# GpSimd multiplies half of the convolution layer norm's pieces; state rows and weights move behind the last block; first and last norm by chunks

### What is the reference?

```python
for layer in range(4):
    if layer % 2 == 0:                      # pooling || spatial gate
        z = rmsnorm(x, g) @ w_in;  a = z[..., :512];  u, v = split(gelu(z[..., 512:]))
        pool = (window_means(a) - a) grouped @ pool_w * scale      # windows 2, 4, 8, 16
        gate = u * (tril(w_s) @ layernorm(v) + b_s)                # chunks of 128 tokens
        x = x + concat(pool, gate) @ w_out
    else:                                   # Conformer convolution
        z = rmsnorm(x, g) @ w_pw1;  glu = z[..., :1024] * sigmoid(z[..., 1024:])
        c = causal_depthwise_conv(glu, width 31) + b
        x = x + silu(layernorm(c)) @ w_pw2
    x = x + square(relu(rmsnorm(x, g) @ w1)) @ w2                  # 1024 -> 4096 -> 1024
y = rmsnorm(x, g_final)
```

### What does the change do?

GpSimd multiplies two of the four pieces of each tile of the convolution's layer norm by the root: pieces 0 and 1 of the first tile, 1 and 3 of the others. The last four chunks of the pointwise weights and the stored state rows are issued after the last convolution block has landed. In the first norm x comes in four transfers, and squares are summed on TensorE chunk by chunk; the v projections run with the chunk in the outer loop. In the first gating layer the norm of the next tile moves behind the u projection, the gate's constant is made right behind the first v projection, and the output and first MLP weights are loaded later. In the last MLP quarter the decode tile goes before tile 3, whose squares are summed as its chunks are added. The diff, cut to its core:

```diff
+    def steps(l):
+        return [(q, ti) for q in range(4) for ti in ((0, 1, 2, 4, 3) if (l, q) == (DEPTH - 1, 3) else range(5))]
...
-                return "y", l, ti - 2
+                return "y", l, (0, 2, 1)[ti - 2]
...
-        for h in range(2):
-            SP.e.dma_start(out=X[:, 4 * h:4 * h + 4, 0:512], in_=xv[:, 4 * h:4 * h + 4, 0:512]).then_inc(*d_x[h].up("x", 16))
+        for h in range(4):
+            SP.e.dma_start(out=X[:, 2 * h:2 * h + 2, 0:512], in_=xv[:, 2 * h:2 * h + 2, 0:512]).then_inc(*d_x[h].up("x", 16))
...
+        conv_landed(SP, l, NB - 1)
...
     def pool_program():
         POOL.wait_ge(*d_x[0].at("x"))
         load_va(0, 0)
+        pool_ws(0)
         load_va(0, 1)
         load_u(0)
-        pool_ws(0)
-        load_out(0)
-        load_w1(0, 0)
...
+            if l == 0 and T < 2:
+                POOL.wait_ge(*d_x[T + 4].at("x"))
+                (load_out(0) if T == 0 else load_w1(0, 0))
...
+    def times_root(eng, l, t, g):
+        eng.wait_ge(*croot.at((l, t)))
+        eng.wait_ge(*cnorm.at((l, t, g, "mean")))
+        eng.e.tensor_tensor(out=two(g, t), in0=two(g, t), in1=by8(rs[t % 2]).unsqueeze(1).to_broadcast([128, 2, 8, 64]),
+                            op=ALU.mult).then_inc(*(proot if eng is POOL else cnorm).up((l, t, g)))
+    def rooted_piece(t, g):
+        return proot if g in ((1, 3) if t else (0, 1)) else cnorm
...
-        conv_landed(POOL, l, NB - 9)
-        POOL.e.dma_start(out=pw2[:, 4:6, :], in_=pw2_v[:, 4:6, :]).then_inc(*d_pw2[1].up(l, 16))
         conv_landed(POOL, l, NB - 1)
-        POOL.e.dma_start(out=pw2[:, 6:8, :], in_=pw2_v[:, 6:8, :]).then_inc(*d_pw2[2].up(l, 16))
+        for j in (1, 2):
+            POOL.e.dma_start(out=pw2[:, 2 * j + 2:2 * j + 4, :], in_=pw2_v[:, 2 * j + 2:2 * j + 4, :]).then_inc(*d_pw2[j].up(l, 16))
+        for t in range(4):
+            for g in (1, 3) if t else (0, 1):
+                times_root(POOL, l, t, g)
...
+    def pe_square_sum(key, b, k, made):
+        PE.wait_ge(*squared.at(key + ("chunk", made)))
+        ins = PE.e.matmul(psum[:, b, :], lhsT=ones_b[:], rhs=norm_dst(key)[:, k, :], start=(k == 0), stop=(k == 7),
+                          skip_group_check=True)
+        if k == 7:
+            ins.then_inc(*ssum.up(key))
...
-        outer(3, 4)
-        if l == DEPTH - 1:
-            pe_norm(("y", l, 3))
-            pe_norm(("y", l, 4))
...
+                if last and o > 1:
+                    pe_square_sum(("y", l, 3), nb, o - 2, o - 2)
+            if last:
+                for k in (6, 7):
+                    pe_square_sum(("y", l, 3), nb, k, k)
...
-            PE.wait_ge(*normed.at(("a", l, T, 7)))
             PE.wait_ge(*d_w[VA][0].at((l, "va")))
             m = min(t.n, 128)
-            for k2 in range(t.n // 128 or 1):
-                b = pe_take(("v", l, T, k2), vgelu, (l, T, k2))
-                mm8(psum[:m, b, :], lambda k: Av[:, k, t.x0 + k2 * 128:t.x0 + k2 * 128 + m],
-                    lambda k: w_v[:, k, :]).then_inc(*vacc.up((l, T, k2)))
-            PE.wait_ge(*d_w[VA][1].at((l, "va")))
-            four(aacc, "a", acopied, T, w_a, T > 0)
-            if T < 4:
-                for key in AB_NORMS[l][T]:
-                    pe_norm(key)
-                if T:
-                    proj(T - 1)
-            PE.wait_ge(*d_w[U][0].at((l, "u")))
-            four(uacc, "u", ugelu, T, w_u)
+            parts = range(t.n // 128 or 1)
+            vb = [pe_take(("v", l, T, k2), vgelu, (l, T, k2)) for k2 in parts]
+            for k in range(8):
+                PE.wait_ge(*normed.at(("a", l, T, k)))
+                for k2 in parts:
+                    ins = PE.e.matmul(psum[:m, vb[k2], :], lhsT=Av[:, k, t.x0 + k2 * 128:t.x0 + k2 * 128 + m],
+                                      rhs=w_v[:, k, :], start=(k == 0), stop=(k == 7), skip_group_check=True)
+                    if k == 7:
+                        ins.then_inc(*vacc.up((l, T, k2)))
             if T == 0:
                 PE.wait_ge(*ready.at(("ws", l)))
                 b = pe_take(("rs", l), ready, ("cst", l))
                 PE.e.matmul(psum[:, b, :], lhsT=ones_b[:], rhs=wmT.rearrange("p h t -> p (h t)"), start=True, stop=True
                             ).then_inc(*rsum.up(l))
+            if T == 1 and l == 0:
+                pe_ab_gate(0, 0)
+            PE.wait_ge(*d_w[VA][1].at((l, "va")))
+            four(aacc, "a", acopied, T, w_a, T > 0)
             if T < 4:
+                if l or T > 1:
+                    for key in AB_NORMS[l][T]:
+                        pe_norm(key)
+                if T:
+                    proj(T - 1, (), AB_NORMS[l][T] if (l, T) == (0, 1) else ())
+            PE.wait_ge(*d_w[U][0].at((l, "u")))
+            four(uacc, "u", ugelu, T, w_u)
+            if l == 0 and T == 0:
+                pe_norm(AB_NORMS[0][0][0])
+            elif T < 4:
...
+        ACT.e.activation(out=warm[:], in_=eps_t[:], func=AF.Square).then_inc(*warmed.up("start"))
+        for h in range(4):
+            ACT.wait_ge(*d_x[h].at("x"))
+            ACT.e.activation(out=norm_dst(("a", 0, 0))[:, 2 * h:2 * h + 2, :], in_=X[:, 2 * h:2 * h + 2, 0:512], func=AF.Square
+                             ).then_inc(*squared.up(("a", 0, 0, "chunk", 2 * h + 1)))
...
+            act_squares(("y", l, 4), 0)
+            for c in range(8):
+                ACT.wait_ge(*xnew.at(("o", l, 3, 3, c)))
+                ACT.e.activation(out=norm_dst(("y", l, 3))[:, c, :], in_=X[:, c, TILES[3].x0:SEQ], func=AF.Square
+                                 ).then_inc(*squared.up(("y", l, 3, "chunk", c)))
+                if c == 6:
+                    act_root(("y", l, 4))
+            act_root(("y", l, 3))
...
+            late = l == 0 and T < 2
...
+            if late:
+                for key in keys:
+                    if T == 0:
+                        act_squares(key, 0)
+                        act_squares(key, 1)
+                    act_root(key)
+                gelu_u(T)
...
+        conv_landed(ACT, l, NB - 9)
+        squares(6, (0, 1))
+        preload(AF.Ln, [(l, "ln")] + [(l - 2, "silu") if l > 1 else "start"])
+        conv_landed(ACT, l, NB - 1)
+        squares(7, (0, 1))
...
+                DVE.wait_ge(*rsum.at(l))
+                DVE.wait_ge(*d_abp.at(l))
+                for hd in range(4):
+                    DVE.e.scalar_tensor_tensor(out=Cst[:, hd, :], in0=psum[:, banks.of["rs", l], 128 * hd:128 * hd + 128],
+                                               scalar=pc(PC_GLB + 4 * i + hd), in1=Cst[:, hd, :], op0=ALU.mult, op1=ALU.add
+                                               ).then_inc(*ready.up(("cst", l, hd) if hd < 3 else ("cst", l)))
...
+        for g in (2, 3):
+            times_root(DVE, l, 0, g)
+        for g in range(3):
             minus_mean(1, g)
-            if g % 2:
-                add(0, g - 1)
-                add(0, g)
+        add(0, 0)
+        add(0, 1)
+        minus_mean(1, 3)
+        add(0, 2)
+        add(0, 3)
         sample_in(1)
-        for g in range(4):
-            times_root(1, g)
-            if g < 3:
-                copies(g, (2, 3))
-            add(0, g + 4)
+        for g in (0, 2):
+            times_root(DVE, l, 1, g)
+            copies(g // 2, (2, 3))
+            add(0, 4 + g)
+            add(0, 5 + g)
```

More of the change, by code:

```diff
@@ L147, in write_program @@
     d_const, d_blk = signal("d_const"), signal("d_blk")
-    d_x = [signal("d_x%d" % i) for i in range(6)]
+    d_x = [signal("d_x%d" % i) for i in range(8)]
     d_abp, d_ws, d_hist, d_st, d_gv, d_old = (signal(n) for n in ("d_abp", "d_ws", "d_hist", "d_st", "d_gv", "d_old"))
@@ L302, in write_program @@
             big_norms += [("c", l, 2), ("c", l, 3), ("f", l, 0), ("f", l, 1)]
-        big_norms += [ffn_norm(l, q, ti) for q in range(4) for ti in range(5) if ffn_norm(l, q, ti)]
+        big_norms += [ffn_norm(l, q, ti) for q, ti in steps(l) if ffn_norm(l, q, ti)]
     big_norms += [("y", 3, 3)]
@@ L644, in mm8, with pe_project @@
         return ins
-    def pe_project(acc, key, w, ti):
+    def pe_project(acc, key, w, ti, norms=()):
         t = TILES[ti]
         for o in range(8):
+            if o == 4:
+                for norm in norms:
+                    pe_norm(norm)
             if ti < 4 or o == 0:
@@ L686, in outer @@
                 if key and o == 5:
+                    if last:
+                        banks.n = nb + 7
                     pe_norm(key)
@@ L694, in outer @@
                     ins.then_inc(*oacc.up(point))
[L696 to L704, removed]
-        outer(3, 4)
-        if l == DEPTH - 1:
-            pe_norm(("y", l, 3))
-            pe_norm(("y", l, 4))
+                if last and o > 1:
+                    pe_square_sum(("y", l, 3), nb, o - 2, o - 2)
+            if last:
+                for k in (6, 7):
+                    pe_square_sum(("y", l, 3), nb, k, k)
+        seq = steps(l)
+        for n, (q, ti) in enumerate(seq):
+            hidden(q, ti)
```

(32 more changed lines are left out.)

154 lines of the change are left out of this document (69 added, 85 removed).

### What does the profiler show before the change?

The page is one execution under the profiler, slowest core; times in us unless marked ns, Lnnn a source line. Parts: engine busy times, 40 slices in busy tenths (PEclk is TensorE's granted clock), DMA queues, the critical chain, the costliest instruction groups (busy, mean ns, idle before and its releaser), DMA issues.

```text
span 2828.6 us, 41899 instructions; the slowest of 8 cores (2824.4 to 2828.6 us)
## 1 busy us (share of the span) xinstructions
PE 2647.9 (94%) x15375; PEld 1274.1 (45%) x15375; DVE 1463.0 (52%) x2298; ACT 842.4 (30%) x1288; POOL 210.4 (7%) x255
## 2 busy tenths in 40 slices
PE   4999999999986899999999999999999688999997
PEld 1444444444462444444444444444445434444443
DVE  3876443444456664344577653344534576544446
ACT  3443211132345521111334322121233554111122
POOL 2320000000010000000033100000002000000000
PEclk8999999999998999999999999999999899999998
DMA  9225303112292713213030713213026826213002
GB/s 194 51 46 88 51 10 60 30 30 18 46 144 39 112 21 60 30 30 47 3 58 8 106 20 60 30 31 60 1 22 106 115 29 95 31 30 60 1 16 108
DMA packets 169734, 148.58 MB, mean 53 GB/s; under 512 B 66784, under 2 KB 134752, under 8 KB 169440
## 3 DMA queue, kind: packets, MB, share of 16 engines
q0 software_dynamic: 87600, 97.36, 23.3%
q1 hardware_dynamic: 81936, 48.55, 9.3%
HBM read 204.11 MB, written 14.15 MB: 77 GB/s over the span
## 4 chain that ended last, share of the span: by engine, by line
PE 83%; DVE 6%; DMA 5%; issue 3%; ACT 2%; SPq 0%; POOL 0%; DVEq 0%; ACTq 0%; POOLq 0%
PE psum L643 78%; DMA ring<-work 3%; PE psum L873 2%; DMA work<-wsTs 1%; PE psum L860 1%; DVE A L1198 1%; DVE A L1189 1%; ACT work L954 1%; PE psum L842 0%; DVE X L1198 0%; PE psum L639 0%; DVE work L1189 0%; DVE ring L1454 0%; DVE X L1215 0%; DVE work L1239 0%
## 5 line engine op out<-in xcount | busy, mean ns | idle before, releaser
L643 PE MATMUL psum<-A,ring 128*128 128x512 bf16 (+1 forms) x6400 | 1175.6, 344 | 13.5 <-DVE A L1198 5.8
L643 PE MATMUL psum<-work,ring 128*128 128x512 bf16 (+1 forms) x6400 | 1156.3, 342 | 2.5 <-DVE work L1198 2.5
L643 PEld LDWEIGHTS psum<-A,ring 128*128 128x128 bf16 x6400 | 542.0, 98 | 625.7 <-issue 35.5
L643 PEld LDWEIGHTS psum<-work,ring 128*128 128x128 bf16 x6400 | 538.8, 98 | 606.5 <-issue 3.4
L954 ACT ACTIVATE work<-psum 128x512 f32<-128x512 f32 x528 | 315.1, 597 | 1425.8 <-PE psum L643 1417.0
L1215 DVE TENSOR_TENSOR X<-psum,X 128x512 f32<-128x512 f32 x660 | 450.7, 689 | 414.9 <-PE psum L643 388.5
L1239 DVE TENSOR_TENSOR work<-psum,work 128x512 bf16<-128x512 f32 x528 | 362.7, 691 | 572.6 <-ACT work L954 572.3
L1198 DVE SCALAR_TENSOR_TENSOR A<-X,pcols_sb,n_rt 128x512 bf16<-128x512 f32 x192 | 139.7, 747 | 9.4 <-ACT n_rt L939 9.4
L461 POOL DMA_DIRECT2D ring<-ffn_w x48 | 42.2, 886 | 1160.7 <-PE psum L643 989.9
L926 ACT ACTIVATE A<-X 128x2048 bf16<-128x2048 f32 (+1 forms) x63 | 109.2, 1760 | 41.2 <-DMA X<-xT 29.9
L1386 DVE TENSOR_TENSOR ring<-psum,work 128x512 bf16<-128x512 f32 x64 | 44.2, 691 | 138.7 <-PE psum L643 117.7
(11 more groups left out here) (120 smaller groups left out, 1042.4 us busy)
## 6 DMA issues: line engine op xcount, KB each, us to landing
ring<-ffn_w POOLq DMA_DIRECT2D x32, 1024.0 KB, 16.2
ring<-ffn_w POOLq DMA_DIRECT2D x16, 2048.0 KB, 20.1
ring<-work SPq DMA_DIRECT2D x128, 128.0 KB, 6.1
ring<-c_w_pw POOLq DMA_DIRECT2D x4, 2048.0 KB, 15.4
yT<-X SPq DMA_DIRECT2D x8, 1024.0 KB, 4.2
ring<-ab_w_in POOLq DMA_DIRECT2D x6, 1024.0 KB, 14.4
X<-xT SPq DMA_DIRECT2D x3, 2048.0 KB, 25.0
A<-ring SPq DMA_DIRECT2D x80, 64.0 KB, 2.6
```

Of the source, the lines that this page charges most:

```text
L643: ins = PE.e.matmul(out, lhsT=lhs(k), rhs=rhs(k), start=(k == 0), stop=(k == 7), skip_group_check=True)
```

### What were the times without the change?

| what | value |
|---|---|
| three timed executions | 2829.35, 3094.63, 3186.87 us (median 3094.63) |
| profiled execution, its own time | 2829.65 us |
| its span, slowest core (core 7) | 2828.6 us |
| spans of the 8 cores | 2824.4 to 2828.6 us |
| mean granted clock of TensorE, by core | 0.976 to 0.978 |
| TensorE matmul busy | 2647.9 us, 94% |
| VectorE busy | 1463.0 us, 52% |
| ScalarE busy | 842.4 us, 30% |
| GpSimd busy | 210.4 us, 7% |
| chain that ended last | PE 83%, DVE 6%, DMA 5%, issue 3%, ACT 2% |

### What did the forecast say?

TensorE, busy for 94% of the span, was taken to bound the kernel, so only its idle stretches could be won. From 2829.4 us, 14 + 10 + 5 + 7 = 36 us gave 2793 us, 80% range 2776 to 2814.

### Faster or slower?

The edit saved 0.67% of the run time.

The changed kernel takes 2856.75 us in the median of seven executions (2809.64 to 3197.24), beside 2832.02 us (2828.91 to 3271.97) for the kernel before on the same chips. The ratio is 0.9933 with a 95% interval from 0.9919 to 0.9947: 0.67% less, which on 2829 us is 19 us, 15 to 23. The profiled execution took 2815.03 us, with spans of 2802.8 to 2814.0 us and clocks of 0.979 to 0.982.

A forecast was written before the change was run, and what follows sets the result against it.

The forecast's parts named there:

- Start: Start of the program: first projection some 5 us earlier, u projection ahead of the second tile's norm, fewer competing weights; 14 us.
- Convolution layers: Two convolution layers: GpSimd's early start, one piece less behind the first sums, freed last landing, earlier table load; 10 us.
- the piece less behind the first sums: In each convolution layer's norm: one piece less behind the first sums is worth about 1 us.
- the landing of the last block and the earlier table load: In each convolution layer: last block's landing, freed of state rows and weights, with the earlier table load; about 2 us.
- Third layer: Third layer: TensorE's 6.0 us wait on the gate's constant table goes, the constant made right behind the first projection; 5 us.
- End: Last norm: its 7.43 us wait for squares and sums shrinks, big tile last, squares summed as pieces come; 7 us.
- The way to slower: GpSimd and VectorE slow one another, 5 us GpSimd pieces delay SiLUs, output weights stall: 2850 us; slower by over 2%: 0.04.

### Why was the prediction half right?

The prediction was 2793 us, 36 us less than before, from four terms: start 14, convolution layers 10, third layer 5, end 7. Measured are 19 us (15 to 23). It had the direction right and twice the size. The 19 us, taken off the 2829.4 us that it started from, give 2810 us, near the upper edge of its range of 2776 to 2814; the plain median of the seven executions, 2856.75 us, lies outside it.

The main cause of the measured outcome: TensorE is busy for 94% of the span, and the change won only where it shortened the path to TensorE's next work without putting other work into VectorE's order in front of it. That was so in the two convolution layers, 5.5 and 6.5 us, 12.0 of a total of 17.8 us in the profiled execution. Elsewhere most of what the removed wait had cost came back a few microseconds later, as waits on weights at the start and as waits on VectorE at the start, in the third layer and at the end.

- **Start, 14 us predicted, 2.6 measured: the term that failed most.** Its steps: a first projection 5 us earlier, fewer weights beside the transfer of x, and the 10.87 us wait for the second tile's norm filled by the u projection. The first projection came 3.1 us earlier and no more. The second tile's x landed no sooner (41.7 us, mean of the cores, in both kernels), while the second load of the first layer's weights landed at 34.5 us and not at 30.8, so that the projection behind the first one, which had not waited, now waited 4.27 us for them (on the slowest core). The second tile's first projection did come 9.4 us earlier (58.0 us against 67.4, mean of the cores). What the prediction did not follow is the tile after: ScalarE took its squares at 78.46 us, though its x had landed at about 57 us, and VectorE stood idle for 5.91 us in front of them. With the squares alone moved to 57.83 us, the stretch to the second gate fell by a further 6.5 us (102.7 to 96.2) and the mean span from 2808.7 to 2804.1 us.
- **Convolution layers, 10 us predicted, 12.0 measured: near in size, in part by luck.** For the two layers the prediction had 6 us for GpSimd and for the piece less behind the first sums, and 4 us for the landing of the last block and the earlier table load. From that landing to the first product behind SiLU the kernel took 11.32 us before, 9.05 us after and 10.81 us with all multiplications put back on VectorE: 3.5 us for GpSimd and 1.0 us for the table load over both layers. With the loads and state rows put back the two layers lost 5.6 us. So the smaller part was GpSimd's and the larger that of the landing, the reverse of the forecast, and some 2 us lie in the convolution blocks, for which it had no term. The 2.1 us for a GpSimd piece was close: 2.35 us.
- **Third layer, 5 us predicted, about 2 measured.** The 6.0 us wait for a bank of the gate's constant did go. But from the v projection's start to VectorE's first gate piece it took 33.6 us before and 33.0 after, and TensorE met VectorE at the next bank (2.9 us) and at the gate (1.8 us). With the v projection's loop order put back the two stretches stayed as they were (493.5 and 41.4 us against 493.6 and 41.3); with the constant made later 1.4 us left the first and 1.6 us came into the second. The step that failed: reading a wait's length as what its removal is worth.
- **End, 7 us predicted, 0.6 measured.** The tail after the last product shortened by 8.5 us (21.0 to 12.5), more than forecast. The last MLP grew by 7.9 us (470.1 to 478.0), since eight multiplications of the tile before, 5.38 us in a block, stood in front of the last tile's additions; TensorE waited 3.56 us and then took 3.62 us for eight matmuls instead of 1.89. With these multiplications taken one after each addition, 6.5 of the 7.9 us came back and the mean span fell from 2808.7 to 2803.4 us.
- **The way to slower did not come.** A GpSimd piece of 5 us was feared; it was 2.35 us, and once a layer 3.19. VectorE's multiplications were slowed beside it, up to 3.36 us from 1.21, but the first SiLU hangs on GpSimd's piece, not on them. A stall for the delayed output weights was feared too; TensorE waited for no transfer of them.

What stays open: some 2 of the 12.0 us of the convolution layers; what of the start's new order made the weights land later; and the third layer, where no run made VectorE's chain shorter. The 6.5 us in a stretch became 4.6 and 5.3 us in the mean spans, which is within their scatter: taking each of the four stretch differences (6.5, 6.5, 3.7 and 5.6 us) off the span of its kernel gives 2807.4 to 2810.6 us for after by estimate, beside 2808.7 measured. No kernel with both reorderings was run.

### What carries over to other kernels?

A wait that is removed is worth only what the next wait on the same engine leaves of it. So follow the work that was moved aside, in the order of each in-order engine, up to the next point where the bounding engine needs it; here that would have found the late squares at the start and the block of eight multiplications at the end, some 6 us each. And where work waits for a small last transfer, look first at what else is in flight then: holding back weights and state rows that nobody needs yet won 5.6 us over two layers, giving half of the multiplications behind the transfer to a second engine 3.5 us.

### What did the runs show of the hardware?

VectorE and GpSimd slow one another only for some operands. All multiplications by the root in after, core 3: duration in ns as least, median and greatest, then first and last start.

```profile
L611 POOL TENSOR_TENSOR ring<-ring,work x16: 2340/2357/3193, 860.0 to 2295.1; 128x1024 f32<-128x1024 f32 x16
L611 DVE TENSOR_TENSOR ring<-ring,work x16: 1207/1216/3364, 862.8 to 2301.0; 128x1024 f32<-128x1024 f32 x16
```

A VectorE multiplication of 128x1024 f32 with both operands in SBUF took 1.21 us alone, and up to 3.36 us beside GpSimd's (862.84 us: two in 4.00 us). One such pair, on the same core:

```profile
875.50 2.35 POOL L611 TENSOR_TENSOR ring<-ring,work 128x1024 f32<-128x1024 f32 x1 [3.89 <-DVE ring L1523]
877.07 1.86 DVE L611 TENSOR_TENSOR ring<-ring,work 128x1024 f32<-128x1024 f32 x1
```

GpSimd's piece ends at 877.85 us, VectorE's at 878.93, 1.08 us later. The slowest one ends at 914.15 us, 1.08 us behind the GpSimd piece that ends at 913.07. So the slowed piece did not share the time: its length is what was left of GpSimd's piece and about 1.1 us more. VectorE's subtraction of the same size (L1523), one operand in PSUM, was not slowed: on core 4 all 32 took 1.21 us, some of them while GpSimd multiplied. The Trainium skill, "GPSIMD Engine Reference", section "Specifications", states that the engine's SBUF interfaces are shared with VectorE, with contention for VectorE instructions that have two SBUF inputs. The trace agrees with it: 1.86 to 3.36 us for VectorE's multiplications with two SBUF inputs beside GpSimd's, 1.21 us for the subtractions. GpSimd took 2.35 us against VectorE's 1.21 us for one piece, 1.94 times as long.

The last landing of the convolution blocks came 2.6 us later (11.0 us instead of 8.4 after the last block's product, mean of the cores and of both layers; 12.5 instead of 8.0 on core 4 in the first layer) when weights and state rows were in flight beside it, although GpSimd had issued the weights and SyncE the blocks. The Trainium skill, "DMA: Bandwidth & Descriptors", section "Issuing engines are not separate DMA queues", says that transfers started by any of these engines run on the same 16 DMA engines and interleave. The later landing with the loads put back agrees.

Here a short wait cost TensorE more than its own length. Two stretches of the end of after, core 3: busy time (and instructions) of each engine, then TensorE's granted clock, the share of the transfers' engines and GB/s.

```profile
2763.20:2775.00 11.80, 11.80 (x56) 5.31 (x55) 10.58 (x16) 7.07 (x8) 0.00 (x0) 1.00 0.49 179
2789.20:2792.80 3.60, 3.60 (x10) 1.35 (x9) 0.00 (x0) 0.65 (x2) 0.00 (x0) 0.50 0.23 85
```

Behind the wait of 3.56 us the clock is granted at 0.50, the lower of its two levels (1.2 GHz); in the stretch where TensorE had not waited it is 1.00. Eight matmuls took 3.62 us and the next eight 2.67, not 1.89 each, so the wait cost another 2.5 us there.
